# One layer of a pooling, forgetting-attention and SSD trunk on eight cores: earlier loads for the first head, another order of products, pooling parts and decay sums

### Which function is being tuned?

```python
# one layer (DEPTH 1); prompt of 2048 positions, sample of 64 positions behind a cache of 256
def pool_mixer(u, u_hist, pos, pool_w, pool_scale):      # trailing means over 2/4/8/16 frames
    ...
        groups.append(window_sum / count - uf[:, :, sl])
    y = jnp.einsum('blgc,gcd->blgd', d, pool_w)
    return y * pool_scale, ext[:, -POOL_HIST:]

def fox_attend(q, k, v, c_q, c_k, pos_q, pos_k):         # 6 heads of 64, c = cumulative log forget
    s = jnp.einsum('bqhd,bkhd->bhqk', q, k) * (HEAD_DIM ** -0.5)
    s = s + jnp.swapaxes(c_q, 1, 2)[..., :, None] - jnp.swapaxes(c_k, 1, 2)[..., None, :]
    s = jnp.where(pos_k[None, :] <= pos_q[:, None], s, -jnp.inf)
    p = jax.nn.softmax(s, axis=-1)
    return jnp.einsum('bhqk,bkhd->bqhd', p, v)

def ssd_scan(x, dt, a, bm, cm, h0, q_len):               # 6 heads, state 128
    def step(h, inp):
        ...
        cum = jnp.cumsum(dtc * a, axis=1)
        last = cum[:, -1]
        w_s = jnp.exp(last[:, None] - cum) * dtc
        h_new = h * jnp.exp(last)[..., None, None] + jnp.einsum('bsgr,bsgrp,bsgn->bgrpn', w_s, xc, bc)
    ...

def run_trunk(x, ...):
    h = layer_norm(x, ln_in_g, ln_in_b)
    proj = h @ w_in; u, q, k, v, f_raw, z, xbc, dt_raw = split(proj)
    logf = log_sigmoid(f_raw + fox_b_f); c = cumsum(logf)
    mixed = concat([pool_mixer(u), fox_attend(q, k, v, c), gated_rms_norm(ssd_scan(silu(conv(xbc))), z)])
    h = layer_norm(ALPHA * h + mixed @ w_out, ...)
    return layer_norm(ALPHA * h + swiglu(h, w_gate, w_up, w_down), ...)
```

### What was edited?

Four things change. The queries and the long row of keys of head 0 are issued after the third key output (`ko` 2), ahead of the last weight unit's load; the decay rows of each head have a function of their own, and those of head 0 follow the stores that they wait for; the load of head 0's second key tile and values follows at once, where it stood after group `x` 6. At the first unit of each head but the first, the values of three units before are taken ahead of the new head's scores, and head 0's `maximum` is moved into `scan_a`. The eight pooling parts go from units 1, 2, 9, 9, 11, 18, 18, 27 to units 9, 9, 11, 18, 18, 20, 27, 27. The five products of the decay sums of a slab (6 columns each) become two products of 18 columns, over two operands with zeros in one of their thirds; VectorE fills these with two more small operations in each of the seven slabs ahead of the own one.

```diff
--- before.py
+++ after.py
@@ -217,7 +217,7 @@
     for _at, _step in ((1 if _c else 2 - HU, "a"), (3, "g"), (4, "c"), (5, "s"), (6, "y")):
         DVE_AT.setdefault(_n + _at, []).append((_step, _c))
 SCAN_AT[34], SCAN_AT[35], SCAN_AT[40] = ("pool", 0), ("states", 0), ("states", 1)
-for _part, _n in enumerate((1, 2, 9, 9, 11, 18, 18, 27)):
+for _part, _n in enumerate((9, 9, 11, 18, 18, 20, 27, 27)):
     DVE_AT.setdefault(_n, []).append(("pool", _part))
 
 
@@ -371,6 +371,7 @@
     spy, spa, spe, spw, spl, spr = (sb(f"sp_{n}", [P, 3, FH + SH]) for n in "yaewlr")
     lf, zero, tile_sums = sb("lf", [P, KB, FH]), sb("zero", [P, 1]), sb("tile_sums", [P, P])
     dtv, dta = sb("dtv", [P, 3, SH]), sb("dta", [P, 3, SH])
+    dta_after, dta_ones = sb("dta_after", [P, 3, SH]), sb("dta_ones", [P, 3, SH])
     ex, w6 = sb("ex", [P, 3 * SH]), sb("w6", [P, 2, SH])
     ws6 = sb("ws6", [P, SH])
     state = [sb("state_own", [NST, SSD_W]), sb("state_sample", [NST, SSD_W])]
@@ -542,12 +543,19 @@
         if h == 0:
             sp.wait_ge(k_out, 16 * (2 * SLABS + 2))
             sp.wait_ge(ckv_out, 16 * 4)
-            sp.wait_ge(c_out, 32)
         if h < 2:
             sp.wait_ge(sets_clear, CLEARED["keys", h])
         else:
             sp.wait_ge(s_mm, (h - 1) * HU)
         sp.dma_start(raw_view(kBt[i])[0:HD, 0:KUSED], k_hi_ch[own, 0:KUSED]).then_inc(b_in[i], 16)
+        if h:
+            head_decays(sp, h)
+
+    def head_decays(sp, h):
+
+        i = h % 2
+        if h == 0:
+            sp.wait_ge(c_out, 32)
         for r, scr in enumerate((c_hi_rows, c_lo_rows)):
             row = raw_view(kBt[i])[HD + 2 + r:HD + 3 + r, :].rearrange("o (i t) -> o i t", t=P)
             sp.dma_start(row, scr.rearrange("(i h) t -> h i t", h=FH)[h:h + 1]).then_inc(b_in[i], 16)
@@ -654,6 +662,9 @@
                     sp.wait_ge(evac[g % RING], g // RING + 1)
                     sp.dma_start(t["out_k"][i * P:i * P + r], kout[0:r, :]).then_inc(ko_out, 16)
                 if s == OWN:
+                    if (kind, i) == ("ko", 2):
+                        head_queries(sp, 0)
+                        head_keys(sp, 0)
                     for u in LOAD_AFTER.get((kind, i), []):
                         w_load(sp, WUNIT[u])
                     if (kind, i) == ("v", 14):
@@ -669,10 +680,9 @@
                         sp.wait_ge(c_rows, 2)
                         sp.dma_start(c_hi_rows, raw_view(cT_hi[0:KB * FH, :])).then_inc(c_out, 16)
                         sp.dma_start(c_lo_rows, cT_lo[0:KB * FH, :]).then_inc(c_out, 16)
-                        head_keys(sp, 0)
+                        head_decays(sp, 0)
+                        head_load(sp, 0)
                     if (kind, i) == ("x", 6):
-                        head_queries(sp, 0)
-                        head_load(sp, 0)
                         head_keys(sp, 1)
                         head_queries(sp, 1)
         sp.wait_ge(gates_done, SLABS)
@@ -896,10 +906,8 @@
             if s:
                 pe.wait_ge(st_done, s)
             out = bank(SUM)
-            for at, parts in ((0, ((after, 0), (ones, 1))), (6, ((after, 1),)), (12, ((ones, 0), (ones, 1)))):
-                for m, (lhs, j) in enumerate(parts):
-                    mm = pe.matmul(out[:, 384 + at:390 + at], lhs, dta[:, j, :], start=(m == 0), stop=(m == len(parts) - 1))
-            mm.then_inc(sums_done, 1)
+            pe.matmul(out[:, 384:402], after, dta_after[:, :, :], start=True, stop=False)
+            pe.matmul(out[:, 384:402], ones, dta_ones[:, :, :], start=False, stop=True).then_inc(sums_done, 1)
 
         def prefix_state(s):
             pe.wait_ge(bt_done, 2 * s + 2)
@@ -1030,6 +1038,8 @@
             pe.matmul(bank(P_BANK)[:, 396:402], ones[0:r, :], dta[0:r, j, :], start=True, stop=True)
             for g in range(SG):
                 pe.matmul(bank(Q_BANK)[0:r, 256 + g * P:256 + g * P + r], cv[:, 3 + g, a:a + r], cv[:, 5 + g, a:a + r], start=True, stop=True)
+            if c == 0:
+                maximum(0)
             for g in range(SG):
                 mm = pe.matmul(bank(R_BANK)[0:r, g * 192:(g + 1) * 192], cv[:, 5 + g, a:a + r], st[:, g * 192:(g + 1) * 192],
                                start=True, stop=True)
@@ -1080,17 +1090,18 @@
         scan_steps = {"a": scan_a, "g": scan_g, "c": scan_c, "y": scan_y, "pool": lambda c: pool_products(), "states": states_out}
 
         scan_a(0)
-        maximum(0)
         for n in range(RING):
             last = max(g for g in range(len(GROUPS)) if g % RING == n)
             pe.wait_ge(evac[n], last // RING + 1)
         for n in range(NUNITS):
             h = n // HU
             before, behind = CHUNKS_AT.get(n % HU, ((), ())) if h + 1 < FH else ((), ())
+            if h and n % HU == 0:
+                values(n - LAG)
             scores(n)
             for m in before:
                 chunk(h + 1, m)
-            if n >= LAG:
+            if n >= LAG and n % HU:
                 values(n - LAG)
             for m in behind:
                 chunk(h + 1, m)
@@ -1679,7 +1690,12 @@
                 ch.done(v.tensor_scalar(lf[0:DEC, KB - 1, :], l[0:DEC, 2, 0:6], -1.0, None, ALU.mult))
             ch.done(v.tensor_copy(dtv[:, 0:m, :], l[:, :, 6:12]))
             ch.wait()
-            v.tensor_tensor(dta[:, 0:m, :], l[:, :, 6:12], rep(a_neg), ALU.mult).then_inc(gates_done, 1)
+            if s == OWN:
+                v.tensor_tensor(dta[:, 0:m, :], l[:, :, 6:12], rep(a_neg), ALU.mult).then_inc(gates_done, 1)
+                return
+            ch.step(v.tensor_tensor(dta_after[:, 0:TPS, :], l[:, :, 6:12], rep(a_neg), ALU.mult))
+            v.tensor_copy(dta_ones[:, 0, :], dta_after[:, 1, :])
+            v.tensor_tensor(dta_ones[:, 2, :], dta_after[:, 0, :], dta_after[:, 1, :], ALU.add).then_inc(gates_done, 1)
 
         def prefix_weights(s):
 
@@ -1737,6 +1753,8 @@
         ch.done(v.memset(zero[:, :], 0.0))
         ch.done(v.memset(fd[:, :, :], 0.0))
         ch.done(v.memset(state[0][:, :], 0.0))
+        ch.done(v.memset(dta_after[:, 2, :], 0.0))
+        ch.done(v.memset(dta_ones[:, 1, :], 0.0))
         v.memset(xr[:, 0:5, 0:CHIST], 0.0)
         v.memset(raw_view(ncol[:, :, :]), 0.0).then_inc(zeros_done, 1)
         def plain_norm(tile):
```

### Where does the old version spend its time?

The page is one execution under the profiler, slowest core; times in us unless marked ns, Lnnn a source line. Parts: engine busy times, 40 slices in busy tenths (PEclk is TensorE's granted clock), DMA queues, the critical chain, the costliest instruction groups (busy, mean ns, idle before and its releaser), DMA issues.

```text
span 743.8 us, 12450 instructions; the slowest of 8 cores (731.0 to 743.8 us)
## 1 busy us (share of the span) xinstructions
PE 701.5 (94%) x5117; PEld 673.5 (91%) x5117; DVE 466.5 (63%) x928; ACT 273.3 (37%) x438; POOL 33.7 (5%) x55
## 2 busy tenths in 40 slices
PE   3899999999999999999899999999799999999994
PEld 2899999999999999998778888889699999999993
DVE  6877666666666772465565877686846655565435
ACT  4455151515151515234233333435543334433320
POOL 1100000000000000020210000000000000000003
PEclk9999999999999999999889999999799999999997
DMA  8862222221214012325775556865147455554401
GB/s 218 214 196 82 82 62 78 65 72 50 78 44 125 12 46 72 101 63 163 159 158 121 96 112 123 197 258 171 59 145 253 171 178 187 196 177 171 170 1 59
DMA packets 67577, 92.65 MB, mean 125 GB/s; under 512 B 34400, under 2 KB 57208, under 8 KB 61632
## 3 DMA queue, kind: packets, MB, share of 16 engines
q1 hardware_dynamic: 65248, 84.69, 40.1%
q10 hardware_dynamic: 2272, 7.16, 3.1%
HBM read 76.72 MB, written 13.15 MB: 121 GB/s over the span
## 4 chain that ended last, share of the span: by engine, by line
PE 82%; DVE 7%; DMA 4%; ACT 3%; issue 2%; POOL 0%; POOLq 0%; SPq 0%; ACTq 0%; DVEq 0%
PE psum L843 21%; PE psum L844 21%; PE psum L845 21%; PE psum L1010 5%; PE psum L926 2%; PE psum L991 2%; PE psum L812 2%; PE psum L992 1%; DMA real<-in_c_real 1%; DMA xb<-in_x_win 1%; PE psum L890 1%; PE psum L909 1%; PE psum L901 1%; DMA kB<-c_lo_rows 1%; PE psum L1159 1%
## 5 line engine op out<-in xcount | busy, mean ns | idle before, releaser
L1961 DVE TENSOR_TENSOR s_lo<-s_raw,s_hi 128x2048 fp32r<-128x2048 f32 x37 | 84.8, 2292 | 73.7 <-ACT s_hi L1475 73.5
L1475 ACT ACTIVATE s_hi<-s_raw 128x2048 fp32r<-128x2048 f32 x35 | 67.1, 1916 | 113.8 <-PE psum L845 113.8
L843 PE MATMUL psum<-h_hi,s_hi 128*128 128x264 f32 x352 | 101.2, 288 | 0.0
L844 PE MATMUL psum<-h_lo,s_hi 128*128 128x264 f32 x352 | 101.0, 287 | 0.0
L845 PE MATMUL psum<-h_hi,s_lo 128*128 128x264 f32 x352 | 100.6, 286 | 0.0
L843 PE MATMUL psum<-hT_hi,wx_hi 128*128 128x256 f32 (+1 forms) x320 | 94.0, 294 | 1.5 <-DVE hT_lo L1761 0.8
L845 PE MATMUL psum<-hT_hi,wx_lo 128*128 128x256 f32 (+1 forms) x320 | 91.9, 287 | 0.0
L844 PE MATMUL psum<-hT_lo,wx_hi 128*128 128x256 f32 (+1 forms) x320 | 91.9, 287 | 0.0
L843 PE MATMUL psum<-hT_hi,wk_hi 128*128 128x256 f32 (+2 forms) x248 | 74.3, 299 | 0.7 <-DVE wk_lo L1583 0.7
L845 PE MATMUL psum<-hT_hi,wk_lo 128*128 128x256 f32 (+2 forms) x248 | 72.5, 292 | 0.0
L844 PE MATMUL psum<-hT_lo,wk_hi 128*128 128x256 f32 (+2 forms) x248 | 72.5, 292 | 0.0
(11 more groups left out here) (282 smaller groups left out, 1552.1 us busy)
## 6 DMA issues: line engine op xcount, KB each, us to landing
s_raw<-in_w_stream SPq DMA_DIRECT2D x37, 1024.0 KB, 5.0
xb<-in_x_win ACTq DMA_DIRECT2D x13, 512.0 KB, 3.8
w_raw<-in_w_ch SPq DMA_DIRECT2D x10, 512.0 KB, 4.2
kB<-k_hi_ch SPq DMA_DIRECT2D x6, 592.0 KB
kA<-k_hi_ch SPq DMA_DIRECT2D x6, 592.0 KB, 6.8
kA<-k_lo_ch SPq DMA_DIRECT2D x6, 592.0 KB, 9.1
v_heads<-v_stage SPq DMA_DIRECT2D x16, 192.0 KB, 2.3
k_hi_ch<-kst_hi SPq DMA_DIRECT2D x8, 384.0 KB, 2.6
```

Of the source, the lines that this page charges most:

```text
L843: pe.matmul(out, lhs[0], rhs[0], start=first, stop=False)
L844: pe.matmul(out, lhs[0], rhs[1], start=False, stop=False)
L1475: a.activation(s_hi[u % HR][:, :, :], s_raw[u % RR][:, :, :], ACT.Copy).then_inc(s_hi_done, 1)
L1961: v.tensor_tensor(s_lo[u % HR][:, :, :], s_raw[u % RR][:, :, :], raw_view(s_hi[u % HR][:, :, :]), ALU.subtract).then_inc(s_lo_done, 1)
```

### How fast was the old version?

| what | value |
|---|---|
| device time, median of 3 (lowest, highest) | 749.94 us (747.36, 760.86) |
| profiled execution, its own time | 745.56 us |
| profiled execution, slowest core (5) | span 743.8 us, granted clock 0.973 |
| the other seven cores | 731.0 to 737.3 us, granted clock 0.978 to 0.987 |
| PE busy | 701.5 us, 94% |
| VectorE busy | 466.5 us, 63% |
| ScalarE busy | 273.3 us, 37% |
| mean DMA rate | 125 GB/s |
| chain of waits, share of TensorE | 82% |

### Faster or slower?

New time over old: 0.9877, so faster.

The changed kernel takes 737.26 us (median of 6, 735.18 to 771.32) where the kernel before takes 748.23 us beside it. The ratio of the two is 0.9877, with an interval of 0.9842 to 0.9912: faster by 1.2%, about 9 us. The ends of the two ranges, 760.86 and 771.32 us, come from executions in which one die ran at a lower clock; the ratio leaves them out. The kernel before itself took 741 to 748 us at the median from one set of runs to the next, so the experiments are told by their ratio to it, measured on the same chip in the same set of runs.

A forecast was written before the change was run, and what follows sets the result against it. TensorE, busy 94% of the span, was taken as the bound. Terms 4.2 + 2.5 + 1.5 - 0.5 + 3 + 2 - 1 + 1 gave 12.7 us on the slowest core, taken as 11 us: 739 us, range 732 to 747 us.

The forecast's parts named there:

- Decay sums: In each of seven slabs, six records fewer at near 0.10 us each save about 0.6 us: 4.2 us, all on TensorE's path.
- Order at the head boundaries: Scores wait 3.0 us in six pieces for the row of maxima; values placed in front recover 2.5 us.
- Pooling parts: Taking two out of head 0 frees about 1.5 us of waits for VectorE's maxima; later units give back some 0.5 us.
- First chunk: Its 3.7 us wait shrinks by 3 us, with 2 us less slow clock; delaying the last weight unit may cost 1 us.
- The clock: The low clock around 384 us may shift or stay; counted as 1 us of gain.
- The slowest core: The other seven, ending 6 to 13 us earlier with hardly any first-chunk gain, then set the end: 11 us gained.

### Why was the prediction right in its time, and where its terms were wrong?

The prediction was 739 us, and the kernel took 737.26 us, faster by 1.2% (0.9877 of the time before). The main cause is that TensorE, which bounds the kernel, was relieved of work and of waits in two places. Padding the decay sums of a slab from five products into two shortened the seven slabs by 4.2 us on every core (234.6 to 230.4 us over six of the seven sums). Taking ready products ahead of those that wait, together with moving the pooling parts to later units, shortened the heads by 4.9 us on the mean core (115.7 to 110.8 us) in the profiled execution. The fourth part, loading queries and keys of head 0 earlier, gave nothing: in the profiled execution 1.3 us were lost ahead of the first scores.

Each part was taken out of the changed kernel by itself. "Mean span" is the mean of the eight cores' spans over all executions that the ratio counts. The kernel before had 735.9 and 735.5 us in two sets of runs, so a difference of half a microsecond says nothing here.

| what was put back | ratio to the kernel before (95%) | mean span, us |
|---|---|---|
| nothing (the changed kernel) | 0.9877 (0.9842 to 0.9912) | 729.8 |
| the old decay sums | 0.9945 (0.9908 to 0.9981) | 732.9 |
| the old order of products | 0.9929 (0.9891 to 0.9968) | 731.6 |
| the old units of the pooling parts | 0.9918 (0.9878 to 0.9958) | 730.0 |
| the old loads | 0.988 (0.9812 to 0.9949) | 725.4 |

The sums are the part whose gain the time itself shows best. For the order, the waits in the traces and the mean span agree. For the pooling parts, the traces show the waits and the clock change, but no gain in the span is shown. With the old loads a typical core was 4.4 us faster and the kernel, by its ratio, no slower.

**Decay sums: right, a little small.** The prediction counted six records fewer at 0.10 us in each slab, 4.2 us in all. A slab's sums took 1.04 us and take 0.36 us, 0.70 us per slab in the transposes' times, 4.9 us over seven slabs if the first is like the other six. That three times the columns cost nothing is the point: a record of 6 columns took 0.104 us, and one of 18 columns takes 0.09 us. The Trainium skill, TensorE: Matmul & The Clock Gate, section LDWEIGHTS (loading the stationary operand), has the loading time of the stationary operand go by its columns, P / 1.2 ns, an estimate of 107 ns at 128 columns; the trace's spacing of 104 ns is close to it and that of 90 ns below it, while the load records themselves last 187 to 192 ns each and overlap. No run changed the columns of the stationary operand, so the rule itself isn't put to the proof here. Measured is that the number of products was paid for, and not their width between 6 and 18 columns. Nothing was taken back by VectorE: with the new sums alone in the kernel before, the slabs were as short (230.4 us) and the heads as long as before (115.6 against 115.7 us).

**Order at the head boundaries: right in the wait, and its clock left out.** The prediction counted 2.5 us for the values that now stand ahead of each new head's scores. The waits for the row of maxima, 3.0 us in six pieces on every core, are gone, and putting the old order back cost 2.7 us in the heads on a core that kept its clock. What the prediction didn't count is the clock behind these waits. In the kernel before, three cores (2, 4 and 6) fell to the lower level right behind waits of 0.72 and 0.29 us at head 0's first two units. Core 2, TensorE's timeline and two stretches (length, busy of the five engines, granted clock, DMA):

```profile
370.97 0.27 PE L991 MATMUL psum<-qA,kA 128*128 128x64 f32 x1 [0.72 <-ACT qB L1410]
372.82 0.39 PE L991 MATMUL psum<-qA,kA 128*128 128x256 f32 x1 [0.29 <-ACT probs L1417]
```

```profile
372.00:374.00 2.00, 1.71 (x14) 1.57 (x13) 1.42 (x4) 1.53 (x7) 0.00 (x0) 0.90 0.87 189
374.00:376.00 2.00, 2.00 (x11) 1.80 (x11) 1.83 (x5) 0.80 (x2) 0.00 (x0) 0.50 1.02 246
```

With the old order put back, and no pooling part in head 0, five cores fell there again. In the changed kernel none did.

**Pooling parts: right in their balance of waits, both sides too small, and no gain shown in the span.** Taking two pooling parts out of head 0 was to free 1.5 us of waits for VectorE and to give back 0.5 us at the later units. With the parts back at their old units, the waits for VectorE in the heads were 4.8 us against 3.7 us, 1.1 us in balance; but one wait of 2.85 us had gone and smaller ones, 1.75 us more in all, had come at the later units. What was mis-sized is the freed wait, since it was read from one core. The slowest core before (5) ran this stretch at the lower clock, where TensorE is slower to its next chunk and so waited only 0.75 us for VectorE. Four other cores waited 2.85 us for the same two pooling parts. Core 0, then core 5, in the kernel before:

```profile
381.08 0.79 PE L926 MATMUL psum<-kB,qC 68*128 68x512 f32 x1 [2.85 <-DVE mx L1706]
```

```profile
388.77 0.79 PE L926 MATMUL psum<-kB,qC 68*128 68x512 f32 x1 [0.75 <-DVE mx L1706]
```

With the old units and all else as changed, all eight cores had the long wait and fell to the lower clock by its end or right behind it, and the mean of the heads was 1.8 us longer.

**First chunk: wrong for the kernel.** The prediction gave 3 us and 2 us of clock for the early loads against 1 us for the last weights behind them. The core that had waited 3.7 us took 80.1 us from the last transposes to the first scores before, and 75.5 us after. But that the loads did this isn't shown: with the old loads and all else as changed, no core waited more than 1.05 us ahead of its first chunk or took more than 73.8 us. On a typical core it went the other way. The 0.9 MB of queries and keys stand ahead of the last 512 KB of weights, the weights are converted late and TensorE waits for them a second time, about 1 to 3 us, and VectorE is then behind with its convolutions, so that a chunk waits 0.8 to 1.1 us more for a maximum. With the old loads this stretch was 2.9 us shorter on the mean core and the kernel, by its ratio, as fast. Loading the last weights ahead of the keys, all else as changed, took both waits away on all cores and 2.0 us off, which shows that the order of the two loads is most of the cost. So the step that failed is the price of the early loads: 1 us was counted against 5 us of gain, and the mean core lost 2.9 us by them and had next to nothing to gain. The timeline of the issuing queue on core 5 of the changed kernel:

```profile
340.03 0.53 SPq L572 DMA_DIRECT2D qC<-qst_hi  x1
340.60 1.21 SPq L572 DMA_DIRECT2D qA<-qst_hi  x2
341.86 0.58 SPq L573 DMA_DIRECT2D qB<-qst_lo  x1
342.55 0.51 SPq L550 DMA_DIRECT2D kB<-k_hi_ch  x1
343.10 0.57 SPq L535 DMA_DIRECT2D w_raw<-in_w_ch  x1
```

The weights' load is issued 3.1 us after the queries' first. The Trainium skill, DMA: Bandwidth & Descriptors, section Queues, rings and completion order, says that each DMA engine consumes the descriptors of a row in ring order, by which the weights also wait for the bytes ahead of them. The 2.0 us of the run with the weights in front fit this, but that run moved the issue as well, so it doesn't part the two.

**The clock: counted at 1 us, worth more.** Putting the order back raised the mean of the heads by 4.2 us, where a core that kept its clock lost 2.7 us; the other 1.5 us are put down to the clock, as no core waited for a load in these heads. With the pooling parts back it is 1.8 us against 1.1 us of waits. The core that kept its full clock before had heads of 113.5 us, the other seven 115.3 to 116.7 us. The stretch of the heads before, on core 1 and on core 2:

```profile
363.00:500.00 137.00, 128.67 (x851) 111.23 (x850) 100.71 (x197) 53.39 (x107) 4.83 (x10) 1.00 0.69 159
...
363.00:500.00 137.00, 130.99 (x832) 112.56 (x831) 101.24 (x198) 52.52 (x105) 4.83 (x10) 0.96 0.66 153
```

After the change five cores kept it, at 109.5 to 109.7 us.

**The slowest core.** The prediction summed 12.7 us on the slowest core and then took 11 us for the kernel, because one of the other seven, which ended at least 6 us earlier but lack the gain at the first chunk, would then be last. Its own terms don't give this. Without the first chunk's 3 + 2 - 1 us the others gain 8.7 us, and the latest of them, at 737.3 us, ends at 728.6 us, ahead of the 731.1 us that are left of 743.8 us. So 11 us was not worked out, and that it came near is luck.

Nor is the measured gain of about 9 us simply the 4.2 and 4.9 us above. The mean core's span fell by 6.0 us (735.5 to 729.5 us in the profiled executions), since 1.3 us were lost ahead of the first scores, 1.5 us stand ahead of the first transposes, where the change only made the first slab's sums shorter, and 0.4 us behind the heads. The slowest core fell by 8.2 us, because it stood 8.3 us above the mean before and 6.1 us after. Before, a core that waited for head 0's keys ended last. After, it is the core with the latest start (66.9 us to its first transposes; the others had 61.1 to 66.5 us), which waited 2.5 us for the keys of head 5 and lost clock there. In the traces of the kernel with the old loads and of that with the weights in front, the slowest cores had waited 2.8 and 1.5 us in just this place. In the kernel before 0.3 us was the longest wait there. The prediction hadn't foreseen this; that faster heads leave the keys' loads less room is the likely reason, and isn't tested. That this tail keeps the gain ahead of the heads from showing in the time is argued from these traces, too; no run took it away.

So the sum came out near by errors of both signs, which is luck: 0.7 us too little for the decay sums and a few microseconds of clock in the heads, against the loads, which were counted as a gain of 4 us on the slowest core and for which the kernel shows none.

### What carries over to other kernels?

In this kernel several products with few columns (6 to 18) and few distinct stationary operands cost by their number: put them side by side behind one stationary operand, with zeros where a term is missing, and each product left out is clear gain while TensorE is the bound. At a point where a product needs a freshly made value, put in front of it older work that is ready; short idle times cost more than their length where the clock falls behind them (4.2 us on the mean core for 2.7 us of waits). Before a load is moved forward, look at what is issued right behind it on the same queue and how much slack that has, and read the waits on several cores, not only on the slowest, whose clock may hide them (0.75 us there, 2.85 us on four others). Take each part of a change out by itself: the early loads stood in a kernel that was faster as a whole, and cost its mean core 4.4 us.

### What did the runs show of the hardware that was not expected?

By the end of an idle time of 2.85 us, or right behind it, the granted clock fell to its lower level for some microseconds (0.70 over 5 us on core 0, with the pooling parts put back, where all eight cores fell), but not on every core of every kernel: with the same wait at the same place in the kernel before, core 1 stayed at 1.00, and cores 0, 3 and 7 fell. Much shorter idle times came right ahead of a fall too: 0.72 and 0.29 us, 1.6 us apart, on cores 2, 4 and 6 of the kernel before, and about 0.6 and 1.0 us, 1.0 us apart, on three cores of the changed kernel. On the other five, the same waits left the clock at 1.00. What tells such cores apart was not settled.
